# Fetching each x tile in two column halves and sharing its sum of squares between ScalarE and VectorE, in an eight-core encoder trunk

## The chip, the cores and the metric

The kernel runs on the 8 cores of one Trainium2 chip. Each core has its own engines: TensorE (PE, with its weight loads shown apart as PEld), VectorE (DVE), ScalarE (ACT), GpSimd (POOL) and SyncE (SP), and 16 DMA engines that the queues of SP, ACT and POOL share. Cores 0 to 3 are one die, 4 to 7 the other. All cores run the same program on their own tokens and talk to nobody. The metric is device microseconds of the slowest core.

## What is computed

Two layers on a stream of 1024 tokens by 1024 channels: a pooling mixer, a squared-ReLU MLP, a shared key/value projection, windowed attention, a second MLP, and RMS norms before each. The change touches only the entrance, the first RMS norm and the mixer behind it:

```python
def rms_norm(x, g):
    y = xf * lax.rsqrt(jnp.mean(xf * xf, axis=-1, keepdims=True) + EPS)
    return (y * g).astype(x.dtype)
...
hn = rms_norm(h, norm_mix_g[l])
if l < N_A_LAYERS:
    h = h + pool_mixer(hn, pool_w[l], pool_scale[l])   # trailing means minus token, then a map per group
h = h + sq_relu_mlp(rms_norm(h, norm_mlp_g[l]), w_up[l], w_down[l])
```

All is float32. The large products are made from three passes over high and low parts.

## The kernel before

Each core computes 128 tokens, and reads a halo of 64 more plus 16 of look-back. They come as two tiles `x[:, t]` of 112 tokens (partitions) by 1024 channels, with 96 new tokens each. For a tile the entrance does this:

- SP fetches `x[:, t]` (448 KB) and the table `bands` (L314, L315), for both tiles, then `pool_w` (L316, 1 MB), then the stream of weight pairs `raw` (L324, 1 MB each), all on one queue. The first five pairs are issued at once; each later pair waits until VectorE has split what lay in its slot. The weights of the whole kernel come this way.
- ACT issues the transfer of `cols` (L382) first of all: 128 rows of 75 numbers, the gains and biases of all norms.
- ACT squares all 1024 channels and one padding column that holds the epsilon, and sums them (L387) into `x_sumsq`. The sum costs a second, short instruction that reads the accumulator.
- POOL raises the sum to the power -0.5 (L341), giving `x_rstd`; VectorE scales `bands` by it (L987).
- PE has meanwhile transposed the tile (L627, eight transposes, each two passes); once `bands_r` is there it multiplies the tile with it (L638, eight matmuls). This makes the trailing means minus the token, normalised.

After both tiles, ACT and VectorE copy the result to `diff`, four chunks each, times a gain of `cols` (ACT L400 for chunks 0, 1, 4, 5; VectorE L992 for 2, 3, 6, 7). Both wait for `cols` just ahead of these copies (L397, L989) and not before. PE then multiplies `pool_w` with `diff` (L650); it waits for `pool_w`, and for the two copies of each group, chunks 0 and 1 first. VectorE adds the result to the stream (`hT`, L1004), ACT and VectorE make high and low parts (`acts`, L405 and L998), and the first MLP begins (L659 for high weights, L666 for low ones). Its first four matmuls need chunks 0 to 3 of `acts`, the next group waits for all eight.

From there on PE runs through the MLP, the projections, the attention and the second MLP, with ACT and VectorE splitting the weights piece by piece (ACT L379, VectorE L978) into a ring of nine pieces.

Nothing is scheduled by a planner: each engine runs its instructions in the order of its block, and waits on semaphores.

Of the kernel before, what the change touches and what calls it, by code (L numbers as in the profile page):

```python
# [26 lines left out]
ALU = mybir.AluOpType  # L27
ACT = mybir.ActivationFunctionType
AX = mybir.AxisListType

P = 128
CORES = 8
SEQ, D, D_FF = 1024, 1024, 4096
# [17 lines left out]
IN_T = OUT_T + LOOK  # L51
HB = 512
# [33 lines left out]
def last_in_slot(j):  # L86

    return max((i for i in range(j) if SLOTS[i] == SLOTS[j]), default=None)
# [58 lines left out]
def trunk(nc, x_tok, bands_in_ap, cols_in, pool_w_in, weights, b_v, norm_f_g, rel_bias,  # L147
          one_hot_in, ident_in, out):
    ctx = ExitStack()
    with ctx:  # L150
        def sb(name, shape, dt=F32):
            return ctx.enter_context(nc.sbuf_tensor(name, shape, dt))

        def sem(name):
            return ctx.enter_context(nc.semaphore(name))
# [17 lines left out]
        cols = sb("cols", [P, N_COLS])  # L173
        zeros = acts[:, :, :].rearrange("p c n -> p (c n)")[:, 0:WARM_N].bitcast(F32)
        ident, mean_ones = sb("ident", [P, P]), sb("mean_ones", [P, P])
        x_sumsq, x_rstd = sb("x_sumsq", [P, 2]), sb("x_rstd", [P, 2])
        mean3, inv_var3 = sb("mean3", [P, 2]), sb("inv_var3", [P, 2])
        mean4, var4, rstd4 = sb("mean4", [P, 2]), sb("var4", [P, 1]), sb("rstd4", [P, 1])
        neg_max, denom, inv_denom = (sb(n, [P, 4, 4]) for n in ("neg_max", "denom", "inv_denom"))
# [4 lines left out]
        with ExitStack() as pooling:  # L184
            def sb_pool(name, shape, dt=F32):
                return pooling.enter_context(nc.sbuf_tensor(name, shape, dt))
            sb_pool("behind", [P, FC // 3, 2 * L0])
            x = sb_pool("x", [IN_T, 2, D + 16])
# [29 lines left out]
        x_squares = [tile[0:IN_T, :, :].rearrange("p a b -> p (a b)").bitcast(BF16) for tile in (tmp_s, tmp_a)]  # L218
# [19 lines left out]
        def raw_pair(j):  # L238
            slot = SLOTS[j]
            if slot < RAW // 2:  # L240
                return raw[:, 2 * slot:2 * slot + 2, :]
            return (raw_layer1, raw_query)[slot - RAW // 2][:, :, :]
# [16 lines left out]
        def sqT_bank(b):  # L259
# [2 lines left out]
        diag_dram = nc.dram_tensor("diag_dram", [N_HEADS, CHUNK, N_DIAG], F32, kind="Internal").ap()  # L262


        x_in = [sem(f"x_in{t}") for t in range(2)]
        bands_in = [sem(f"bands_in{t}") for t in range(2)]
        cols_in_sem, pool_w_in_sem, xT_full, xT_copied = (
            sem(n) for n in ("cols_in", "pool_w_in", "xT_full", "xT_copied"))
# [1 line left out]
        raw_in = [sem(f"raw_in{i}") for i in range(RAW // 2 + len(LATE))]  # L270
        w_hi, w_lo = sem("w_hi"), sem("w_lo")
        multiplied = sem("multiplied")
        zeros_set, consts_set, x_padded, x_squared, x_rstd_done = (
            sem(n) for n in ("zeros_set", "consts_set", "x_padded", "x_squared", "x_rstd_done"))
        bands_scaled, diff_full, diff_act, diff_dve = (
            sem(n) for n in ("bands_scaled", "diff_full", "diff_act", "diff_dve"))
        pool_full, h1_done, a_hi, a_lo = (sem(n) for n in ("pool_full", "h1_done", "a_hi", "a_lo"))
# [33 lines left out]
        @block.sync  # L311
        def _(sp):
            for t in range(2):
                sp.dma_start(x[:, t, 0:D], x_tok[t]).then_inc(x_in[t], 16)  # L314
                sp.dma_start(bands[:, t, :], bands_in_ap[t]).then_inc(bands_in[t], 16)  # L315
            sp.dma_start(pool_w[:, :, :], pool_w_in).then_inc(pool_w_in_sem, 16)  # L316
            for j in range(PIECES // 2):
                if j == LATE[0]:
                    sp.wait_ge(multiplied, K0)
                elif j == LATE[1]:  # L320
                    sp.wait_ge(multiplied, V)
                elif j >= RAW // 2:
                    sp.wait_ge(w_lo, 2 * last_in_slot(j) + 2)
                sp.dma_start(raw_pair(j), weights[j].rearrange(  # L324
                    "p (e n) -> p e n", e=2)).then_inc(raw_in[SLOTS[j]], 16)
            sp.wait_ge(final_done[0], 1)
            sp.dma_start(out[:, FINAL[0]], h[:, FINAL[0]]).then_inc(out_done, 16)
            sp.wait_ge(out_done, len(FINAL) * 16)
# [39 lines left out]
        def _(act):  # L368
# [10 lines left out]
                act.activation(split[:, p % SPLIT, 0, :], raw_pair(j)[:, p % 2, :], ACT.Copy).then_inc(w_hi, 1)  # L379


            act.dma_start(cols[:, :], cols_in).then_inc(cols_in_sem, 16)  # L382
            act.wait_ge(x_padded, 1)
            act.activation(x_squares[0][:, D + 1:D + 2], x[:, 0, D:D + 1], ACT.Square)
            for t in range(2):
                act.wait_ge(x_in[t], 16)
                act.activation(x_squares[t][:, 0:D + 1], x[:, t, 0:D + 1], ACT.Square,  # L387
                               accum_out=x_sumsq[0:IN_T, t:t + 1]).then_inc(x_squared, 1)

            for i in range(4):  # L390
                t, k = i // 2, i % 2
# [25 lines left out]
            for pair in range(FC // 2):  # L417
                f = 2 * pair
# [179 lines left out]
            for e, part in enumerate(LAST[:-1]):  # L598
                act.wait_ge(h4_done, e + 1)
                if e:  # L600
                    act.wait_ge(h4_squared, e)
                act.activation(tmp_a[:, 0, 0:part.stop - part.start], h[:, part], ACT.Square, scale=D ** -0.5,
                               accum_out=mean4[:, e:e + 1]).then_inc(h4_squared, 1)
# [9 lines left out]
        def _(pe):  # L613
# [8 lines left out]

            pe.wait_ge(ident_set, 1)
            for t in range(2):
                pe.wait_ge(x_in[t], 16)
                for c in range(DC):
                    mm = pe.transpose(bank[X_T + 2 * t + c // 4][:, (c % 4) * IN_T:(c % 4 + 1) * IN_T],  # L627
                                      x[:, t, c * P:(c + 1) * P], ident[0:IN_T, 0:IN_T])
                    if c % 4 == 3:
                        mm.then_inc(xT_full, 1)  # L630
                if t == 0:
                    for _ in range(FILL):
                        pe.matmul(bank[0][:, 0:WARM_N], zeros[:, 0:P], zeros[:, :], start=True, stop=True)

                pe.wait_ge(bands_scaled, t + 1)
                for c in range(DC):
                    g = c // 2
                    mm = pe.matmul(banks[:, DIFF + g, (c % 2) * L0 + t * OUT_T:(c % 2) * L0 + (t + 1) * OUT_T],  # L638
                                   x[:, t, c * P:(c + 1) * P], bands_r[:, t, g * OUT_T:(g + 1) * OUT_T],
                                   start=True, stop=True)  # L640
                    if t:
                        mm.then_inc(diff_full, 1)
# [269 lines left out]
            for b in range(8):  # L912
# [3 lines left out]
                for m in range(4):  # L916
# [6 lines left out]
                    for cc in range(2):  # L923
                        c = 2 * m + cc
# [5 lines left out]
                    for cc in range(2):  # L930
                        c = 2 * m + cc
# [30 lines left out]
        def _(dve):  # L962
# [18 lines left out]
            dve.memset(zeros, 0.0).then_inc(zeros_set, 1)  # L981

            dve.memset(x[:, :, D:D + 1], math.sqrt(D * EPS)).then_inc(x_padded, 1)
            for t in range(2):
                dve.wait_ge(bands_in[t], 16)
                dve.wait_ge(x_rstd_done, t + 1)
                dve.tensor_scalar(bands_r[:, t, :], bands[:, t, :], x_rstd[0:IN_T, t:t + 1], math.sqrt(D),  # L987
                                  ALU.mult, ALU.mult).then_inc(bands_scaled, 1)
# [34 lines left out]
            for pair in range(FC // 2):  # L1023
                f = 2 * pair
                b = up0_banks(pair)
                t = tmp_a[:, pair % 2, 0:2 * L0].rearrange("p (a n) -> p a n", a=2)
# [287 lines left out]
```

## Time and profile before

| | |
|---|---|
| median of 2 runs | 321.79 us (311.51 and 332.08) |
| the profiled execution | 311.14 us |
| its span, slowest core (5) | 309.4 us |
| spans of the cores | 308.1 to 309.4 us |
| PE busy | 299.8 us, 97% |
| PE weight loads busy | 276.0 us, 89% |
| VectorE busy | 250.0 us, 81% |
| ScalarE busy | 218.4 us, 71% |
| GpSimd busy | 8.3 us, 3% |
| mean DMA rate | 268 GB/s |

The page shows one execution, on the slowest core. Instruction times count from the first instruction; what the measured time has beyond the span (311.14 - 309.4 = 1.7 us) lies around it. In the answers of the trace, "idle before <-releaser" is how long the engine stood idle ahead of an instruction, and what ended it. A DMA row gives the issue; the landing stands in the list of DMA issues. The two runs that were timed lie 20 us apart; in the slower, as can happen to any program on all eight cores, a die ran at a lower granted clock. The profiled execution had a granted clock of 0.99 and more on every core and agrees with the faster one.

### The profile page before, as it was taken

The numbers are of one execution on the slowest core, as the hardware profiler recorded it, in microseconds if no ns is written. First come the engines' busy times: TensorE is split into PE (matmuls) and PEld (weight loads), VectorE is DVE, ScalarE is ACT, GpSimd is POOL, SyncE is SP. The second block draws the span as 40 slices with busy tenths as digits, with TensorE's granted clock in tenths as the row PEclk, the third lists the DMA queues.
The fourth block names the chain that finished last, engine by engine and source line by source line (L and its number), as shares of the span: only waits on it lengthen the run. The fifth ranks groups of instructions, "written<-read, shape, count | busy, mean of one in ns | idle before, by whom it ended". The sixth has DMA issues, their size and how long they took to land.

```text
span 309.4 us, 4985 instructions; the slowest of 8 cores (308.1 to 309.4 us)
## 1 busy us (share of the span) xinstructions
PE 299.8 (97%) x1902; PEld 276.0 (89%) x1902; DVE 250.0 (81%) x343; ACT 218.4 (71%) x346; POOL 8.3 (3%) x23
## 2 busy tenths in 40 slices
PE   8989999999999999999999999999999999999992
PEld 4989999999999999999999889678888888999982
DVE  0497999999499977778776699888998889988744
ACT  3686778775377766666755698887999999966612
POOL 1200000010000000000002000000000000000000
PEclk9999999999999999999999999999999999999997
DMA  7999999999958899787797998299999999999601
GB/s 199 290 320 339 331 320 290 220 304 268 359 163 272 291 299 309 253 245 214 229 248 214 269 275 297 64 286 306 269 312 344 315 347 327 339 343 332 231 0 68
DMA packets 12375, 82.78 MB, mean 268 GB/s; under 512 B 1568, under 2 KB 1936, under 8 KB 2752
## 3 DMA queue, kind: packets, MB, share of 16 engines
q1 hardware_dynamic: 11456, 80.27, 82.2%
q0 software_dynamic: 608, 1.99, 3.7%
q8 instruction: 15, 0.25, 0.4%
q10 hardware_dynamic: 288, 0.20, 0.2%
q14 instruction: 8, 0.07, 0.1%
HBM read 81.15 MB, written 1.31 MB: 267 GB/s over the span
## 4 chain that ended last, share of the span: by engine, by line
issue 46%; PE 28%; DVE 14%; DMA 10%; ACT 1%; SPq 1%; POOL 0%; POOLq 0%; DVEq 0%; ACTq 0%
PE banks L659 15%; PE banks L666 9%; DMA raw<-in_weights 6%; DVE split L978 5%; DMA pool_w<-in_pool_w 3%; DVE tmp_s L1033 2%; DVE tmp_a L1029 2%; DVE sq L1038 2%; PE banks L720 1%; DVE acts L998 1%; DVE square_sum L1019 1%; PE banks L650 1%; PE banks L728 1%; PE banks L729 1%; PE banks L730 1%
## 5 line engine op out<-in xcount | busy, mean ns | idle before, releaser
L978 DVE TENSOR_TENSOR split<-raw,split 128x1024 fp32r<-128x1024 f32 x130 | 155.1, 1221 | 26.3 <-ACT split L379 26.1
L379 ACT ACTIVATE split<-raw 128x1024 fp32r<-128x1024 f32 x130 | 132.9, 1052 | 36.7 <-PE banks L666 22.6
L659 PE MATMUL banks<-acts,split 128*128 128x384 f32 x256 | 50.7, 340 | 0.9 <-DVE acts L998 0.9
L659 PE MATMUL banks<-sq,split 128*128 128x384 f32 x256 | 50.4, 339 | 0.6 <-DVE sq L1038 0.6
L659 PEld LDWEIGHTS banks<-acts,split 128*128 128x128 f32 x256 | 43.6, 189 | 1.5 <-DVE acts L998 1.2
L659 PEld LDWEIGHTS banks<-sq,split 128*128 128x128 f32 x256 | 43.0, 189 | 0.8 <-DVE sq L1038 0.8
L666 PEld LDWEIGHTS banks<-sq,split 128*128 128x128 f32 x256 | 33.0, 191 | 0.0
L666 PE MATMUL banks<-sq,split 128*128 128x192 f32 x256 | 33.0, 271 | 0.0
L666 PEld LDWEIGHTS banks<-acts,split 128*128 128x128 f32 x256 | 32.6, 191 | 0.0
L666 PE MATMUL banks<-acts,split 128*128 128x192 f32 x256 | 32.6, 271 | 0.0
L728 PE MATMUL banks<-split,sq 128*128 128x256 f32 (+1 forms) x96 | 30.5, 318 | 0.0
L730 PE MATMUL banks<-split,sq 128*128 128x256 f32 (+1 forms) x96 | 30.5, 318 | 0.0
L729 PE MATMUL banks<-split,sq 128*128 128x256 f32 (+1 forms) x96 | 30.5, 317 | 0.0
L927 PE MATMUL banks<-split,acts 128*128 128x512 f32 x64 | 25.7, 402 | 0.0
L928 PE MATMUL banks<-split,acts 128*128 128x512 f32 x64 | 25.0, 391 | 0.0
L932 PE MATMUL banks<-split,acts 128*128 128x512 f32 x64 | 19.8, 390 | 0.0
L729 PEld LDWEIGHTS banks<-split,sq 128*128 128x128 f32 x96 | 18.2, 189 | 1.5
L728 PEld LDWEIGHTS banks<-split,sq 128*128 128x128 f32 x96 | 18.0, 188 | 1.5
L730 PEld LDWEIGHTS banks<-split,sq 128*128 128x128 f32 x96 | 18.0, 188 | 1.3
L430 ACT ACTIVATE sq<-tmp_s 128x384 fp32r<-128x384 f32 x16 | 8.4, 526 | 14.0 <-DVE tmp_s L1033 14.0
L932 PEld LDWEIGHTS banks<-split,acts 128*128 128x128 f32 x64 | 12.0, 188 | 2.6
L928 PEld LDWEIGHTS banks<-split,acts 128*128 128x128 f32 x64 | 12.0, 188 | 2.3
(155 smaller groups left out, 378.6 us busy)
## 6 DMA issues: line engine op xcount, KB each, us to landing
raw<-in_weights SPq DMA_DIRECT2D x65, 1024.0 KB, 9.5
raw_layer<-in_weights SPq DMA_DIRECT2D x5, 1024.0 KB, 12.8
raw_query<-in_weights SPq DMA_DIRECT2D x4, 1024.0 KB, 11.9
pool_w<-in_pool_w SPq DMA_DIRECT2D x1, 1024.0 KB, 10.0
x<-in_x_tok SPq DMA_DIRECT2D x2, 448.0 KB, 5.6
diag_dram<-diag POOLq DMA_DIRECT2D x1, 768.0 KB, 10.5
bias<-diag_dram POOLq DMA_DIRECT2D x2, 256.0 KB, 14.6
gf_row<-in_norm_f_g POOLq DMA_DIRECT2D x1, 512.0 KB, 13.6
```

Source lines behind the costliest of these rows:

```text
L379: act.activation(split[:, p % SPLIT, 0, :], raw_pair(j)[:, p % 2, :], ACT.Copy).then_inc(w_hi, 1)
L430: act.activation(sq0[:, f:f + 2, 0:L0], tmp_s[:, pair % 2, 0:2 * L0].rearrange("p (a n) -> p a n", a=2), ACT.Copy).then_inc(up_hi, 1)
L659: pe.matmul(dst[:, 0:2 * L0], hi[:, c, :], moving[:, c, :], start=first and c == 0, stop=False)
L666: mm = pe.matmul(dst[:, 0:L0], lo[:, c, :], moving[:, c, 0:L0], start=False, stop=last and c == 7)
L728: pe.matmul(dst, x_hi, split[:, p % SPLIT, 0, w], start=start, stop=False)
L729: pe.matmul(dst, x_lo, split[:, p % SPLIT, 0, w], start=False, stop=False)
L730: return pe.matmul(dst, x_hi, split[:, p % SPLIT, 1, w], start=False, stop=stop)
L927: pe.matmul(dst, acts1[:, c, 0:TOK], hi[:, cc, :], start=c == 0, stop=False)
L928: pe.matmul(dst, acts1[:, c, TOK:2 * TOK], hi[:, cc, :], start=False, stop=False)
L932: mm = pe.matmul(dst, acts1[:, c, 0:TOK], lo[:, cc, :], start=False, stop=c == DC - 1)
L978: dve.tensor_tensor(split[:, p % SPLIT, 1, :], raw_pair(p // 2)[:, p % 2, :], split[:, p % SPLIT, 0, :].bitcast(F32), ALU.subtract).then_i ...
L1029: dve.tensor_tensor(t, banks[:, b:b + 2, 0:L0], t, ALU.add).then_inc(up_summed, 1)
```

## The change

SP fetches each x tile as two transfers of 512 columns with a semaphore each. ACT squares and sums the first half into `x_first`. VectorE then squares the second half with the padding column, and adds `x_first`, in one tensor_tensor_reduce (`square_x`); it waits for the second half, for the padding and for ACT's half. PE's transposes wait for the half that they read. The transfer of `cols` moves from ACT's first place to behind the first half square. The core of the diff:

```diff
             for t in range(2):
-                sp.dma_start(x[:, t, 0:D], x_tok[t]).then_inc(x_in[t], 16)
+                for k in range(2):
+                    half = slice(HB * k, HB * (k + 1))
+                    sp.dma_start(x[:, t, half], x_tok[t][:, half]).then_inc(x_in[t][k], 16)
                 sp.dma_start(bands[:, t, :], bands_in_ap[t]).then_inc(bands_in[t], 16)
...
-            act.dma_start(cols[:, :], cols_in).then_inc(cols_in_sem, 16)
             act.wait_ge(x_padded, 1)
-            act.activation(x_squares[0][:, D + 1:D + 2], x[:, 0, D:D + 1], ACT.Square)
+            act.activation(x_squares[0][:, D:D + 1], x[:, 0, D:D + 1], ACT.Square)
             for t in range(2):
-                act.wait_ge(x_in[t], 16)
-                act.activation(x_squares[t][:, 0:D + 1], x[:, t, 0:D + 1], ACT.Square,
-                               accum_out=x_sumsq[0:IN_T, t:t + 1]).then_inc(x_squared, 1)
+                act.wait_ge(x_in[t][0], 16)
+                act.activation(x_squares[0][:, HB * t:HB * (t + 1)], x[:, t, 0:HB], ACT.Square,
+                               accum_out=x_first[0:IN_T, t:t + 1]).then_inc(x_first_squared, 1)
+                if t == 0:
+                    act.dma_start(cols[:, :], cols_in).then_inc(cols_in_sem, 16)
...
             for t in range(2):
-                pe.wait_ge(x_in[t], 16)
                 for c in range(DC):
+                    if c % 4 == 0:
+                        pe.wait_ge(x_in[t][c // 4], 16)
...
+            def square_x(t):
+                dve.wait_ge(x_padded, 1)
+                dve.wait_ge(x_first_squared, t + 1)
+                dve.wait_ge(x_in[t][1], 16)
+                dve.tensor_tensor_reduce(x_squares[1][:, (HB + 1) * t:(HB + 1) * (t + 1)], x[:, t, HB:D + 1],
+                                         x[:, t, HB:D + 1], 1.0, x_first[0:IN_T, t:t + 1], ALU.mult, ALU.add,
+                                         x_sumsq[0:IN_T, t:t + 1]).then_inc(x_squared, 1)
+
             for t in range(2):
+                square_x(t)
                 dve.wait_ge(bands_in[t], 16)
                 dve.wait_ge(x_rstd_done, t + 1)
```

ACT's order at the entrance, before (`tmp_s` and `tmp_a` take the squares, which nobody reads):

```order
1 L382 DMA cols<-in_cols 128x75
2 L384 ACT_TABLE_LOAD
3 L384 ACTIVATE tmp_s<-x 112x1
4 L387 ACTIVATE tmp_s,x_sumsq<-x 112x1025
5 L387 ACTIVATE tmp_a,x_sumsq<-x 112x1025
6 L394 ACTIVATE hT<-banks 128x4x96 x4
7 L400 ACTIVATE diff<-banks,cols 128x192 x4
```

and after:

```order
1 L386 ACT_TABLE_LOAD
2 L386 ACTIVATE tmp_s<-x 112x1
3 L389 ACTIVATE tmp_s,x_first<-x 112x512
4 L392 DMA cols<-in_cols 128x75
5 L389 ACTIVATE tmp_s,x_first<-x 112x512
6 L398 ACTIVATE hT<-banks 128x4x96 x4
7 L404 ACTIVATE diff<-banks,cols 128x192 x4
```

The transfer of `cols` now stands behind the first half square, with one half square and four copies between it and its first reader.

SP's order, before, up to the weight pairs:

```order
1 L314 DMA x<-in_x_tok 112x1024
2 L315 DMA bands<-in_bands 112x384
3 L314 DMA x<-in_x_tok 112x1024
4 L315 DMA bands<-in_bands 112x384
5 L316 DMA pool_w<-in_pool_w 128x2048
```

and after:

```order
1 L317 DMA x<-in_x_tok 112x512 x2
2 L318 DMA bands<-in_bands 112x384
3 L317 DMA x<-in_x_tok 112x512 x2
4 L318 DMA bands<-in_bands 112x384
5 L319 DMA pool_w<-in_pool_w 128x2048
```

Two more issues stand ahead of `pool_w` and of the weights.

## Rows read from the trace of the kernel before

**Rows 1.** Waits of PE, core 5, 14 to 300 us: total, times, longest.
```profile
PE banks L659 <- DVE acts L998: 0.9, 1, 0.9
PE banks L659 <- DVE sq L1038: 0.6, 1, 0.6
PE banks L824 <- DVE neg_max L1130: 0.6, 1, 0.6
```

**Rows 2.** Span and mean granted clock of three of the eight cores.
```profile
core 2: 308.1 us, clock 0.996
...
core 4: 309.2 us, clock 0.994
core 5: 309.4 us, clock 0.995
```

**Rows 3.** Timeline of core 2: start, duration (us), then the instruction.
```profile
19.38 1.83 PE L659 MATMUL banks<-acts,split 128*128 128x384 f32 x9 [0.86 <-DVE acts L998]
```

**Rows 4.** Timeline of core 4, 0 to 24 us.
```profile
6.74 1.06 ACT L387 ACTIVATE tmp_s<-x 112x1025 bf16<-112x1025 f32 x1 [3.99 <-DMA x<-in_x_tok]
...
7.97 0.56 POOL L341 TENSOR_TENSOR x_rstd<-x_sumsq,neg_half 112x1 f32<-112x1 f32 x1 [6.41 <-ACT tmp_s L387]
...
12.45 1.56 ACT L400 ACTIVATE diff<-banks,cols 128x192 f32<-128x192 f32 x4
...
13.53 5.39 PE L650 MATMUL banks<-diff,pool_w 128*128 128x192 f32 x32
...
20.47 3.74 PE L659 MATMUL banks<-acts,split 128*128 128x384 f32 x20 [0.85 <-DVE acts L998]
```

**Rows 5.** Timeline of core 5, 0 to 24 us.
```profile
0.80 0.39 SPq L314 DMA_DIRECT2D x<-in_x_tok  x1
...
1.25 0.41 SPq L315 DMA_DIRECT2D bands<-in_bands  x1
...
9.33 0.56 POOL L341 TENSOR_TENSOR x_rstd<-x_sumsq,neg_half 112x1 f32<-112x1 f32 x1 [1.96 <-ACT tmp_a L387]
...
9.82 0.73 POOL L343 DMA_DIRECT2D rel<-in_rel_bias  x1
...
12.64 5.17 PEld L650 LDWEIGHTS banks<-diff,pool_w 128*128 128x128 f32 x32 [0.28 <-DMA pool_w<-in_pool_w]
...
23.01 1.06 ACT L379 ACTIVATE split<-raw 128x1024 fp32r<-128x1024 f32 x1 [1.07 <-DMA raw<-in_weights]
```

**Rows 6.** Timeline of core 5, two places further on.
```profile
84.45 1.06 ACT L379 ACTIVATE split<-raw 128x1024 fp32r<-128x1024 f32 x1 [5.07 <-DMA raw<-in_weights]
...
100.97 1.66 PE L659 MATMUL banks<-sq,split 128*128 128x384 f32 x8 [0.64 <-DVE sq L1038]
```

**Rows 7.** DMA issues of core 4: KB each, median us from issue to landing.
```profile
cols<-in_cols ACTq DMA_DIRECT2D x1, 37.5 KB, 6.1
...
one_hot<-in_one_hot POOLq DMA_DIRECT2D x1, 24.0 KB, 7.8
```

**Rows 8.** The same list of core 1.
```profile
cols<-in_cols ACTq DMA_DIRECT2D x1, 37.5 KB, 4.0
```

**Rows 9.** Timeline of core 5, the end: squares, products and a tensor_tensor_reduce.
```profile
301.56 0.63 ACT L602 ACTIVATE tmp_a<-h 128x512 f32<-128x512 f32 x1 [6.58 <-DVE h L1227]
301.56 0.69 DVE L1234 TENSOR_TENSOR tmp_s<-h,gf_row 128x512 f32<-128x512 f32 x1
...
302.69 0.42 DVE L1234 TENSOR_TENSOR tmp_s<-h,gf_row 128x256 f32<-128x256 f32 x1
...
304.06 0.48 DVE L1232 CUSTOM_DVE_ANT_0 tmp_a<-h,mean 128x256 f32<-128x256 f32 x1
...
304.64 0.65 POOL L364 TENSOR_TENSOR rstd<-var,neg_half 128x1 f32<-128x1 f32 x1 [125.31 <-DVE var L1232]
```

**Rows 10.** DMA queues on the page: packets, MB, share of 16 engines' span.
```profile
q10 hardware_dynamic: 288, 0.20, 0.2%
```

More of the change, by code:

```diff
@@ L175, in trunk @@
         ident, mean_ones = sb("ident", [P, P]), sb("mean_ones", [P, P])
-        x_sumsq, x_rstd = sb("x_sumsq", [P, 2]), sb("x_rstd", [P, 2])
+        x_sumsq, x_first, x_rstd = sb("x_sumsq", [P, 2]), sb("x_first", [P, 2]), sb("x_rstd", [P, 2])
         mean3, inv_var3 = sb("mean3", [P, 2]), sb("inv_var3", [P, 2])
@@ L262, in trunk @@
         diag_dram = nc.dram_tensor("diag_dram", [N_HEADS, CHUNK, N_DIAG], F32, kind="Internal").ap()
-        x_in = [sem(f"x_in{t}") for t in range(2)]
+        x_in = [[sem(f"x_in{t}_{k}") for k in range(2)] for t in range(2)]
         bands_in = [sem(f"bands_in{t}") for t in range(2)]
@@ L272, in trunk @@
         multiplied = sem("multiplied")
-        zeros_set, consts_set, x_padded, x_squared, x_rstd_done = (
-            sem(n) for n in ("zeros_set", "consts_set", "x_padded", "x_squared", "x_rstd_done"))
+        zeros_set, consts_set, x_padded, x_first_squared, x_squared, x_rstd_done = (
+            sem(n) for n in ("zeros_set", "consts_set", "x_padded", "x_first_squared", "x_squared",
+                             "x_rstd_done"))
         bands_scaled, diff_full, diff_act, diff_dve = (
```

## The prediction

> **What bounds the kernel now.** I read PE's waits first, since PE is busy for 97% of the span. From 14 us to 300 us PE of core 5 waits three times, 2.1 us in all [rows 1]: once at the first MLP's second group of matmuls, once for `sq` of VectorE, once in the attention. So the kernel is a short entrance and then 289 us in which PE hardly stops. Then I read the spans beside the start of that second MLP group, core by core. Core 2 starts it at 19.38 and ends at 308.1, core 4 starts it at 20.47 and ends at 309.2 [rows 2 to 4]: the difference is 288.7 us in both. A microsecond won or lost at the entrance is thus a microsecond of the span, and nothing later takes it up. Core 5 is the exception: it ends at 309.4 [rows 2] although its `pool_w` stage began at 12.64, 0.9 us ahead of core 4's 13.53 [rows 4, 5]. It loses part of its lead at 100.97, where PE waits 0.64 us for VectorE [rows 6]; ACT had waited 5.07 us for a weight pair until 84.45 [rows 6] and VectorE had not caught up. The change can thus only be worth what it moves in the first 20 us, and the core that matters is the one whose x comes latest, core 4, unless core 5's late weights stay ahead of it.
>
> **What sets the entrance.** In core 4 it is the first x tile: ACT starts its square at 6.74, after 3.99 us of waiting for the tile; POOL starts at 7.97 [rows 4]. From there bands, eight matmuls, eight transposes and eight matmuls follow with PE closed up until the `pool_w` stage at 13.53 [rows 4]. ACT's copies to `diff` start at 12.45 [rows 4], four in 1.56 us, so 0.39 apart. The first two are done some 0.8 us after the start, at 13.25, 0.3 us before PE is free. That is all the slack `cols` will have. In core 5 the stage waits 0.28 us for `pool_w` instead [rows 5], so there an earlier x wins nothing at all.
>
> **The change part by part.** I work it out on core 4.
>
> The sum of squares. Before, from the start of the square to POOL's start: 7.97 - 6.74 = 1.23 us [rows 4]. After, behind the second half: a tensor_tensor_reduce of 513 columns. The trace has one of 256 columns, which starts at 304.06, and POOL starts behind it at 304.64, 0.58 us later [rows 9]. A product of 512 columns takes 0.69 and one of 256 takes 0.42 [rows 9], so 257 more columns cost 0.27; that makes 0.85 us. If its time grew in proportion instead it would be 0.58 x 513/256 = 1.16 us. I take 0.85, since every other VectorE row has a fixed part. The gain is then 1.23 - 0.85 = 0.38 us, at the proportional bound 0.07.
>
> The Trainium skill (Vector Engine (DVE) Microarchitecture Reference, section 7, Points that are easy to get wrong) says that a scalar-tensor-tensor form with two SBUF sources that are not bf16 runs at half throughput. Read on this operation, it would double the 1.05 ns per column of the plain product, and give 0.58 + 0.54 = 1.12 us and a gain of 0.11. But 256 columns at that rate would alone take 0.54 us, and the row has 0.48 [rows 9], so the trace speaks against it here.
>
> But VectorE also waits for ACT's half. A square of 512 columns takes 0.63 [rows 9] where 1025 take 1.06 [rows 4], so start to the next engine's start is 1.23 - 0.43 = 0.80 us. Only if the first half lands 0.8 us or more ahead of the second is that hidden. The two issues on SP are 0.45 us apart (0.80 and 1.25 for x and bands [rows 5]); I take this as the lead of the first half, as both go through the same engines. Then VectorE starts 0.35 us after the second half has landed, and the gain is 0.38 - 0.35 = 0.03. With a lead of 0.8 us it is 0.38. I take 0.1 us. The bounds are a loss of 0.3 (proportional cost, lead 0.45) and a gain of 0.4.
>
> The second half's landing. Before, the tile took 112 rows; now it is 224 half rows. The queue with the smallest packets spent 0.2% of 16 x 309.4 us on 288 packets [rows 10], 34 ns each. As 7 more packets per DMA engine and tile, this bounds the cost at 0.24 us if it all were fixed cost; below it is nothing, as the same bytes move. I take nothing. The second half is issued 0.45 us later than the whole tile was, but the 5 us and more from issue to landing leave it time, with the first half's bytes moving in between; if it did land 0.45 us later, the gain of 0.1 would turn into a loss of 0.3.
>
> `pool_w` and the weights are issued two issues later, 2 x 0.45 = 0.9 us. I cost it at nothing, since the bytes of x and bands in front of them keep the DMA engines busy. If that cover were gone, core 5, where `pool_w` is waited for, would start its stage at 13.5 and end at 310.3, and the weight pair at 84.45 would be later too. The half waits of PE's transposes and VectorE's wait for the padding cost nothing, because PE is at its warm-up matmuls then and the padding is written at the start.
>
> The move of `cols`. It now leaves behind the first half square. In core 4 the half lands at 6.74 - 0.45 = 6.3, and the square ends at 7.0. On POOL a DMA issue behind a computation starts as this ends (9.33 + 0.56 = 9.89, issue at 9.82 [rows 5]), so I take 7.0; ACT could issue as early as 6.3. Landing took 6.1 us in core 4 and 4.0 in core 1 at the start of the kernel [rows 7, 8], among the 4 KB rows of x. The nearest transfer of this size issued among the 8 KB rows of the weights is `one_hot`, 7.8 us in core 4 [rows 7], though from POOL's queue. I take core 4's own 6.1: it lands at 13.1. ACT's copies start there and not at 12.35, two take 0.8, and with the hop to PE the `pool_w` stage starts at 14.0 and not at 13.43. Against 13.53 now it is 0.5 us late. VectorE's own copies start at the same time, and PE needs them only behind four matmuls, so they cost nothing more. Bounds: 4.0 us gives a landing at 11.0 and no wait, 7.8 gives 14.8, a stage at 15.7 and 2.2 us lost.
>
> **The sum.** Core 4: 309.2 + 0.5 = 309.7 us. Core 5: its entrance runs 0.9 us ahead of core 4's, `cols` would land at about 12, and its stage starts within 0.3 us of now, so 309.4 to 309.7. With the 1.7 us around the span, 309.7 becomes 311.4 us. It stands against the profiled execution's 311.14, not against the median of 321.79: that is the middle of two runs, of which the other lies at 311.51.
>
> **The rivals.**
>
> `cols` lands in time. If ACT issues at 6.3, or landing takes under 5.3 us, the copies never wait and only the shorter square counts: core 4 ends 0.1 to 0.4 us sooner, at 308.8 to 309.1. Core 5 stays at 309.4 because of `pool_w` and its late weight pair. The time is 310.8 to 311.1, I say 311.0. For it: core 1's 4.0 us. Against it: core 4's 6.1 at a time when fewer bytes were queued. The Trainium skill (DMA: Bandwidth & Descriptors, Queues, rings and completion order) says that each DMA engine takes turns between the queues packet by packet, several descriptors in one turn; by that rule the eight rows of `cols` per engine would wait for one or two turns only. It would put the time here at 311.0 too; `one_hot`'s 7.8 us does not look like it.
>
> `cols` is as slow as `one_hot`, 7.8 us. Then 2.2 us are lost in core 4, and the time is 313.3. For it: the load at that moment is that of the weights. Against it: POOL's queue is not ACT's.
>
> The other side: `cols` gets its turn only behind the weight pairs issued before it. The place is the wait ahead of the `diff` copies in every core. It decides (2% is 6.2 us) once the landing takes 11.9 us: the stage must then start at 13.5 + 6.2 = 19.7, so `cols` must land at 18.9, 11.9 us after 7.0. Behind the third pair, for which ACT waits until 23.01 [rows 5], the stage would start at 23.9 and the time be 321.5. Against it: `one_hot` is a small transfer issued beside the same pairs, and it landed in 7.8 us.
>
> Late transfers: if the extra issues and packets push the stream back by 0.5 to 0.9 us, core 5's wait at 100.97 grows by as much and the time is 311.6 to 312.1.
>
> **How the numbers follow.** The forecast (`cols` is last at the entrance in the late cores, 0.2 to 1 us lost) has 0.50; `cols` in time 0.25; `cols` like `one_hot` 0.12; late transfers 0.08; behind the weights 0.02; what I have not thought of 0.03. The likeliest time is 311.4 us. The range takes in a gain of 0.4 in the late cores with core 5's stall gone as well (308.8 less 0.3 of spread, plus 1.7: 310.2) and the 7.8 us of `one_hot` (313.3). Faster or slower by over 2%, about what a measurement of this kernel can tell from no change, is nearly ruled out: 0.01 and 0.02, and 0.97 for within 2%.
>
> **What would show it.** ACT's first `diff` copy has idle time ended by the DMA of `cols` in the cores where x is late, core 4 first, and the `pool_w` stage there starts near 14. `cols` is issued near 7 in core 4 and takes 5.5 to 7 us. The tensor_tensor_reduce takes 0.75 us and its start is set by ACT's half and not by the DMA. The span less the start of the second MLP group stays at 288.7 us. Wrong would be: no wait for `cols` anywhere, or a span that does not follow the entrance.

## The result, and the profile after

The changed kernel takes 317.74 us as the median of 11 runs, 316.87 us in the profiled execution, against 311.14 us in the profiled execution before. Undisturbed runs against undisturbed runs the ratio is 1.0148, with a 95% interval of 1.01 to 1.0196: 1.5% slower. The forecast was 311.4 us, a loss too small to be measured; the time lies outside its range of 310.2 to 313.3 us. In some executions of most versions one or more pairs of cores ran at a lower granted clock than the rest, mostly near 0.91, and mostly needed 330 us or more, so the ratios leave these executions out, and "undisturbed" is said below of the other runs and cores.

| | before | after |
|---|---|---|
| profiled execution | 311.14 us | 316.87 us |
| span, slowest core | 309.4 us (core 5) | 315.0 us (core 7) |
| spans of the cores | 308.1 to 309.4 us | 309.6 to 315.0 us |
| second MLP group starts, slowest core of the entrance | 20.47 us (core 4) | 25.13 us (core 7) |
| span less that start | 288.7 us | 289.9 us |

PE's waits in core 7 from 14 to 310 us, the answer to [rows 1], have a new first line. Total, times, longest:

```profile
PE banks L655 <- issue: 3.2, 1, 3.2
PE banks L664 <- DVE acts L1012: 0.9, 1, 0.9
PE banks L829 <- DVE neg_max L1144: 0.6, 1, 0.6
```

The spans and granted clocks, the answer to [rows 2]:

```profile
core 1: 314.9 us, clock 0.983
...
core 4: 312.1 us, clock 0.997
core 5: 310.0 us, clock 0.996
core 6: 309.6 us, clock 0.999
core 7: 315.0 us, clock 0.992
```

And the timeline of core 7, where [rows 4] stood for the slowest entrance before:

```profile
3.57 0.43 SPq L319 DMA_DIRECT2D pool_w<-in_pool_w  x1
...
4.35 0.63 ACT L389 ACTIVATE tmp_s<-x 112x512 bf16<-112x512 f32 x1 [2.05 <-DMA x<-in_x_tok]
4.36 0.41 ACTq L392 DMA_DIRECT2D cols<-in_cols  x1
...
6.07 0.56 POOL L344 TENSOR_TENSOR x_rstd<-x_sumsq,neg_half 112x1 f32<-112x1 f32 x1 [4.51 <-DVE x_sumsq L993]
...
11.22 2.02 PE L643 MATMUL banks<-bands_r,x 112*128 112x96 f32 x16 [0.60 <-DVE bands_r L1001]
15.63 1.36 ACT L404 ACTIVATE diff<-banks,cols 128x192 f32<-128x192 f32 x4 [4.49 <-DMA cols<-in_cols]
16.46 7.12 PE L655 MATMUL banks<-diff,pool_w 128*128 128x192 f32 x32 [3.22 <-issue]
23.28 0.99 PE L664 MATMUL banks<-acts,split 128*128 128x384 f32 x4
25.13 5.13 PE L664 MATMUL banks<-acts,split 128*128 128x384 f32 x28 [0.86 <-DVE acts L1012]
```

Three things are to be seen. First, the transfer of `cols` is issued at 4.36, as soon as the first half of x is there, and ACT waits 4.49 us for it until 15.63. PE has nothing to do between 13.24 and 16.46. Its wait is booked as "issue", but it is the copies to `diff` that are late. The list of DMA issues of core 7 has the time to landing:

```profile
cols<-in_cols ACTq DMA_DIRECT2D x1, 37.5 KB, 11.2
```

Second, the 32 passes of the `pool_w` stage take 7.12 us, where they took 5.39 before [rows 4]. In core 1 the stage takes 8.43 us. The stretches of core 0, whose stage also takes 7.12 us after a gap of 3.29 us, show the cause. The columns are the stretch, its length, busy time of PE, PEld, DVE, ACT and POOL, then the granted clock, the DMA share and GB/s:

```profile
12.00:16.00 4.00, 0.71 (x8) 0.58 (x6) 0.83 (x3) 0.83 (x3) 0.00 (x0) 1.00 0.96 305
...
17.00:20.00 3.00, 3.00 (x11) 3.00 (x10) 1.53 (x4) 1.15 (x3) 0.00 (x0) 0.50 0.99 353
...
21.00:23.00 2.00, 2.00 (x15) 2.00 (x14) 2.00 (x7) 1.99 (x4) 0.00 (x0) 1.00 1.06 336
```

The granted clock is 0.50, the 1.2 GHz level, for the three microseconds from 17 to 20, after PE had stood idle from 12.7 to 16, and then 1.00 again. Four cores (0, 1, 2, 7) had such a fall, all with gaps of 1.84 to 3.29 us; cores 3 and 4, with gaps of 0.79 and 1.32 us, kept the full clock. The Trainium skill (TensorE: Matmul & The Clock Gate, Part 1) names these two levels and says that an idle array is put on the lower; the rows of the four cores agree.

Third, behind the second MLP group core 7 needs 315.0 - 25.13 = 289.9 us, and every core needs 289.7 to 289.95, where it was 288.7 before in seven of eight. So 1.1 us are lost where the change touches no instruction.

Core 7 against core 4 before, in sum: 2.9 us later at the `pool_w` stage (16.46 against 13.53), 1.7 us in the stage (7.12 against 5.39), 1.1 us behind it. That is 5.7 us, and the spans differ by 315.0 - 309.2 = 5.8.

### The profile page after: what moved, and what is told of

Same layout as the page of the kernel before. It is cut to its first block, busy times and chain, and to the rows that moved or that the text cites. A ratio compares the mean times of both kernels' runs of the same rounds, so it can differ in the third digit from the quotient of the medians.

```text
span 315.0 us, 4993 instructions; the slowest of 8 cores (309.6 to 315.0 us)
## 1 busy us (share of the span) xinstructions
PE 302.5 (96%) x1902; PEld 278.7 (88%) x1902; DVE 251.8 (80%) x347; ACT 218.1 (69%) x346; POOL 8.3 (3%) x23
## 4 chain that ended last, share of the span: by engine, by line
PE 51%; issue 41%; DMA 3%; DVE 2%; SPq 1%; POOL 0%; POOLq 0%; ACT 0%
PE banks L664 29%; PE banks L671 18%; DMA pool_w<-in_pool_w 3%; PE banks L655 1%; PE banks L725 1%; DVE acts L1012 1%; PE banks L733 1%; PE banks L734 1%; PE banks L735 1%; SPq L317 1%; PE banks L726 0%; DVE hT L1018 0%; SPq L318 0%; POOL rstd L365 0%; POOLq L150 0%
```

## The experiments

The theory after reading the trace had three terms: `cols` is late because on its way it stands behind what SP issued before it; the wait lowers TensorE's clock; and the new tile `x_first`, 8 bytes, moves every tile declared behind it. Rivals were that the halves themselves cost, that any small transfer is slow beside the weights, and that the rest is noise.

**Undo the move of `cols`.**

```diff
+            act.dma_start(cols[:, :], cols_in).then_inc(cols_in_sem, 16)
             act.wait_ge(x_padded, 1)
...
-                if t == 0:
-                    act.dma_start(cols[:, :], cols_in).then_inc(cols_in_sem, 16)
```

> The changed kernel with one thing undone: the transfer of cols is again ACT's first issue. My theory: the late cols is what costs, so the copies to diff no longer wait for it, the pool_w stage starts at 12.3 to 13.6 us in every core, TensorE's granted clock stays at its upper level, and the time falls from about 317 us to 311 to 312.5 us; about 1.1 us stays, since the span less the start of the second MLP group is 289.8 us in the changed kernel and 288.7 before. Rival: the halves themselves cost (more issues ahead of pool_w, smaller packets), then the stage still starts past 14 us in several cores and the time is 314 us or more.

The `pool_w` stage started at 12.51 to 13.37 us in all eight cores and took 5.4 to 5.5 us, as at the full clock, and no core waited for `cols`. Core 1, timeline:

```profile
0.81 0.41 ACTq L385 DMA_DIRECT2D cols<-in_cols  x1
11.72 1.56 ACT L403 ACTIVATE diff<-banks,cols 128x192 f32<-128x192 f32 x4
12.79 5.39 PE L654 MATMUL banks<-diff,pool_w 128*128 128x192 f32 x32
...
19.74 5.13 PE L663 MATMUL banks<-acts,split 128*128 128x384 f32 x28 [0.85 <-DVE acts L1011]
```

The rest, as I call the span less the start of the second MLP group, stayed long: 289.8 and 290.0 us in the two undisturbed cores, whose spans were 310.1 and 309.7 us. There is no ratio for this run, so the 311 to 312.5 us that I expected of the whole chip were not tested. In this profile the entrance's loss is the move of `cols` and not the halves; what the halves cost by themselves is seen further down.

**Do the move of `cols` alone**, on the kernel before, with whole tiles.

```diff
-            act.dma_start(cols[:, :], cols_in).then_inc(cols_in_sem, 16)
...
                                accum_out=x_sumsq[0:IN_T, t:t + 1]).then_inc(x_squared, 1)
+                if t == 0:
+                    act.dma_start(cols[:, :], cols_in).then_inc(cols_in_sem, 16)
```

> The kernel before with one thing done: whole x tiles, sum of squares on ACT alone, but the cols transfer issued behind the first square. My theory: the transfer of ACT's queue is started only after SP's transfers that were issued before it, pool_w and weight pairs among them; the whole tile lands 1 to 2.5 us later than the first half, so more of SP's weight pairs stand ahead of cols, it lands at 14 to 19 us, and the time is 316 to 321 us with the TensorE clock at its lower level for some us in most cores. Rival (what cols waits for is fixed work of x, bands and pool_w only, or the halves' extra issues make it late): it lands at 12 to 14 us, and the time is 311.5 to 314 us.

Its undisturbed runs took 316.39 and 316.5 us. Its profiled execution is 5.3 us above the one before, where the changed kernel's 5.7 us less the 1.1 us behind the entrance are 4.6: the move of `cols` alone is enough for the whole loss at the entrance. Core 4, timeline:

```profile
5.15 0.38 ACTq L389 DMA_DIRECT2D cols<-in_cols  x1
...
15.51 1.35 ACT L401 ACTIVATE diff<-banks,cols 128x192 f32<-128x192 f32 x4 [4.40 <-DMA cols<-in_cols]
16.34 7.12 PE L651 MATMUL banks<-diff,pool_w 128*128 128x192 f32 x32 [3.98 <-issue]
```

The time is as expected, at the lower end, but not its course: I had `cols` land up to 19 us where the tile is late. It was issued at 4.4 to 5.7 us, behind three to five weight pairs, and the copies began at 14.8 to 15.5 us in every core, no later than with an issue at 4.1 to 4.4. So the later pairs issued ahead of it do not add to its wait. All eight `pool_w` stages ran at the lower clock for a part (7.12 to 8.40 us). The rest was 288.7 to 288.85 us.

**Hold back SP.** The changed kernel, with `pool_w` and the weights issued behind ACT's half square.

```diff
+            sp.wait_ge(x_first_squared, 1)
             sp.dma_start(pool_w[:, :, :], pool_w_in).then_inc(pool_w_in_sem, 16)
```

> The changed kernel with one wait added on SP: pool_w, and all weights behind it, are issued only when ACT's first half square is done, so cols is always issued ahead of them. cols itself is issued as in the changed kernel, at 3.5 to 4.4 us. My theory: cols is late because transfers issued before it on SP's queue are served first, pool_w and weight pairs; with them behind it, it lands by 9.5 us in every core, the copies to diff do not wait for it, the pool_w stage starts at 12.5 to 13.8 us and the time is 312 to 313 us (the 1.1 us of the addresses stay). Rival: cols is slow because it takes turns with large transfers whatever their order, then it still lands at 11 us or later in most cores.

`cols` was issued at 3.55 to 4.08, as in the changed kernel, and landed 5.6 to 6.9 us later, not 8.4 to 11.2. No core waited for it. Core 1, timeline:

```profile
4.08 0.38 ACTq L393 DMA_DIRECT2D cols<-in_cols  x1
4.83 0.35 SPq L320 DMA_DIRECT2D pool_w<-in_pool_w  x1
...
11.69 1.56 ACT L405 ACTIVATE diff<-banks,cols 128x192 f32<-128x192 f32 x4
13.45 5.47 PE L656 MATMUL banks<-diff,pool_w 128*128 128x192 f32 x32 [0.53 <-DMA pool_w<-in_pool_w]
```

The landing in the list of core 1, against 11.2 in core 7 of the changed kernel:

```profile
cols<-in_cols ACTq DMA_DIRECT2D x1, 37.5 KB, 6.1
```

The spans of cores 0 to 4 were 309.6 to 310.3 us. Core 5 had 312.3 for another reason: its second x tile was late, PE idled 1.48 us ahead of its matmuls, and ran them and the stage behind them partly at the lower clock. This tells the order apart from mere company: the same small transfer beside the same large ones, issued at the same time, is 2 to 5 us faster if they are issued behind it.

**Put x_first elsewhere** in the changed kernel, behind the last tile, with `cols` left late.

```diff
-        x_sumsq, x_first, x_rstd = sb("x_sumsq", [P, 2]), sb("x_first", [P, 2]), sb("x_rstd", [P, 2])
+        x_sumsq, x_rstd = sb("x_sumsq", [P, 2]), sb("x_rstd", [P, 2])
...
         sq0 = sb("sq0", [P, FC, 2 * L0], F32R)
+        x_first = sb("x_first", [P, 2])
```

> The changed kernel with x_first declared behind the last tile, so no other tile moves. My theory: the span less the start of the second MLP group is 288.7 us again, the entrance is as in the changed kernel (cols lands at 12 to 16 us, pool_w stage up to 16.5 us), the time is 315 to 316.5 us, 1.1 us below the changed kernel. Rival: 289.8 us stay.

Undisturbed runs: 315.83, 314.85, 314.82 us, two of them just below the 315 to 316.5 that I expected. The rest was 288.6 to 288.8 us in all eight cores. By chance core 3 had its x early and issued `cols` ahead of `pool_w`:

```profile
3.23 0.38 ACTq L393 DMA_DIRECT2D cols<-in_cols  x1
3.56 0.43 SPq L320 DMA_DIRECT2D pool_w<-in_pool_w  x1
...
11.42 1.56 ACT L405 ACTIVATE diff<-banks,cols 128x192 f32<-128x192 f32 x4
...
19.44 5.13 PE L665 MATMUL banks<-acts,split 128*128 128x384 f32 x28 [0.85 <-DVE acts L1013]
```

It landed 6.0 us after its issue and was not waited for; core 1 of the same execution issued it at 4.29, and it landed after 11.5 us. Its span was 313.9 us against core 3's 308.1. The two landings:

```profile
cols<-in_cols ACTq DMA_DIRECT2D x1, 37.5 KB, 6.0
cols<-in_cols ACTq DMA_DIRECT2D x1, 37.5 KB, 11.5
```

Between the two it is not a clean step. Issued within 0.07 us of `pool_w`, on either side, `cols` took 6.2 to 9.9 us in the profiles of all versions that issue it there.

Cores 4 and 5 of this execution also show that the length of a gap does not settle what the clock does. Both had 1.25 us; in core 4 the stage then ran partly at the lower clock, in core 5 it did not:

```profile
14.24 7.12 PE L656 MATMUL banks<-diff,pool_w 128*128 128x192 f32 x32 [1.25 <-issue]
...
14.54 5.44 PE L656 MATMUL banks<-diff,pool_w 128*128 128x192 f32 x32 [1.25 <-issue]
```

**The tile alone**, unused, in the kernel before, of 8 bytes and of three larger sizes. The diff is that of 8 bytes.

```diff
-        x_sumsq, x_rstd = sb("x_sumsq", [P, 2]), sb("x_rstd", [P, 2])
+        x_sumsq, x_first, x_rstd = sb("x_sumsq", [P, 2]), sb("x_first", [P, 2]), sb("x_rstd", [P, 2])
```

> The kernel before with nothing but an unused tile x_first of 8 bytes per partition declared where the change declares it, so every tile behind it (x, sq0, sq1 and others) lies 8 bytes further. No instruction changes. My theory: the 1.1 us by which the changed kernel is longer behind the entrance comes from these addresses; the span less the start of the second MLP group goes from 288.7 to 289.8 us, the matmuls of the down projection from 338 to 341 ns, and the time from 311.4 to 312.5 us. Rival (it comes from the order or timing of the changed entrance): 288.7 and 338 ns stay.

> The kernel before with an unused tile of 64 bytes per partition, not 8, in the place of x_first. My theory: what costs is where a tile starts within a 64-byte line, so 64 bytes change nothing: the span less the start of the second MLP group is 288.7 us and the matmuls of the down projection take 338 ns. Rival: any shift, or the larger total, costs; then 289.8 us and 341 ns as with 8 bytes.

> The kernel before with an unused tile of 256 bytes per partition in the place of x_first. 8 and 64 bytes both gave 289.9 us behind the entrance and 341 ns per matmul of the down projection. My theory: the matmul's moving operand (1536 bytes per row, a multiple of 256) costs more where its start is off a 256-byte boundary; 256 bytes keep it where it was, so 288.7 us and 338 ns. Rival: any shift of the tiles, or a larger total, costs: 289.9 us and 341 ns.

> The same with 128 bytes. If the boundary that counts is 128 bytes or less this is 288.7 us and 338 ns; since 64 bytes cost, I expect it only if the boundary is 128, else 289.9 us and 341 ns. Rival: any shift costs, then 289.9 us too.

| unused tile, bytes | rest, undisturbed cores, us | 384-column matmul of the down projection, ns |
|---|---|---|
| none (before) | 288.6 to 288.8 (core 5: 289.7) | 338 |
| 8 | 289.9 | 341 |
| 64 | 289.85 to 290.4 | 341 |
| 128 | 287.9 (core 3: 288.1, core 2: 289.8) | 338 |
| 256 | 288.6 to 288.9 | 338 |

With 8 bytes, core 0, the group of the down projection's high weights (busy us, mean ns):

```profile
L659 PE MATMUL banks<-sq,split 128*128 128x384 f32 x256 | 50.9, 341 | 0.0
```

With 128 bytes, core 1, the same and one group of the last projection:

```profile
L659 PE MATMUL banks<-sq,split 128*128 128x384 f32 x256 | 50.4, 338 | 0.0
...
L730 PE MATMUL banks<-split,sq 128*128 128x256 f32 x64 | 17.7, 276 | 0.0
```

In the kernel before, core 2, the latter is slower by 3 ns:

```profile
L730 PE MATMUL banks<-split,sq 128*128 128x256 f32 x64 | 17.8, 279 | 0.0
```

So the 1.1 us come from where the tiles lie; the group of the down projection shown gives 0.5 to 0.6 of them. The size of the total is ruled out, since 256 bytes cost nothing. My guess for 64 bytes fell, and 128 bytes gave neither of the two values that I had named. The pattern of 8, 64, 128 and 256 fits a position within 256 bytes, though four sizes don't prove the period.

The 0.8 us that 128 bytes win are not the address alone. In core 2 of the same execution the last projection is as slow as ever, and its rest is 289.8 us, with a wait of 0.6 us for VectorE besides:

```profile
L730 PE MATMUL banks<-split,sq 128*128 128x256 f32 x64 | 17.9, 280 | 0.0
```

All cores run the same program with the tiles at the same places, so something else must also decide between 276 and 280 ns. What it is stays open.

**Is 128 bytes a faster kernel, and do the terms add?** The kernel before with the 128-byte tile, timed, and the changed kernel with `x_first` made 128 bytes wide where it stands.

```diff
-        x_sumsq, x_first, x_rstd = sb("x_sumsq", [P, 2]), sb("x_first", [P, 2]), sb("x_rstd", [P, 2])
+        x_sumsq, x_first, x_rstd = sb("x_sumsq", [P, 2]), sb("x_first", [P, 32]), sb("x_rstd", [P, 2])
```

> The kernel before with the unused tile of 128 bytes, timed. In its profile five undisturbed cores had 287.9 us behind the start of the second MLP group, 0.8 us less than before. My theory: this shows in the time, which falls by 0.5 to 0.8 us against the kernel before on the same chip (ratio 0.997 to 0.9985). Rival: the entrance scatters by a microsecond from run to run and from core to core and the slowest core hides it, ratio 0.999 to 1.001.

> The changed kernel with x_first made 128 bytes wide where it stands, so the tiles behind it lie 128 bytes further and not 8. My theory: addresses and entrance are independent; the late cols stays as it is (landing 12 to 16 us), and the span less the start of the second MLP group is 287.9 us and not 289.8, so the time is 1.9 us below the changed kernel's 316 to 317.7, at 314 to 315.8 us. Rival: 128 bytes helps only the kernel before; 288.7 us or more.

The first came out at a ratio of 1.0005, interval 0.9968 to 1.0041. The rest was 287.9 to 288.3 us in five cores, but 288.8 to 289.4 in three: cores 3 and 6 had the 280 ns in the last projection, core 0 a wait of 1.0 us for VectorE. Core 6 also reached the second MLP group only at 21.01. What is won in the matmuls does not show in the time, though the interval leaves room for the 0.5 to 0.8 us that I expected. The second had a ratio of 1.0114, 1.0068 to 1.0161, median 315.33 us. Its rest was 287.9 in four cores, 288.2 to 288.8 in the others, and its `cols` late as ever (the copies started at 13.5 to 15.0 us in six cores). The three cores with 288.7 and 288.8, the slowest among them, again had 280 ns. So the late `cols` and the place of the tiles act beside each other, and the full 1.9 us came back in four cores only.

**Keep PE busy in the wait.** The changed kernel with matmuls of zeros ("fillers"), into a bank that nobody reads then, ahead of the `pool_w` stage.

```diff
+            pe.wait_ge(xT_copied, 4)
+            for _ in range(5):
+                pe.matmul(bank[7][:, 0:WARM_N], zeros[:, 0:P], zeros[:, :], start=True, stop=True)
             pe.wait_ge(pool_w_in_sem, 16)
```

> The changed kernel with five matmuls of zeros (bank 7, read by nobody) on PE ahead of the pool_w stage, some 3.3 us, so PE is not idle while cols is late. My theory: part of the loss is TensorE's clock, which is granted at its lower level for 3 to 6 us after PE stood idle for 1.8 us or more; with PE busy the granted clock stays at its upper level and the pool_w stage takes 5.4 us in every core instead of 7.1 to 8.4. Cores with cols at 15 us then reach the second MLP group at 22.8 to 23.3 us instead of 24.6 to 25.1, and the slowest core's span is 312.5 to 313.5 us. Rival (the lower clock comes from something else, such as load of all cores): it falls with PE busy as well, and nothing is won.

Core 1, timeline: the fillers, the late copies, the stage, and the second MLP group.

```profile
13.42 3.42 PE L650 MATMUL banks<-acts 128*128 128x384 f32 x10
15.53 1.36 ACT L404 ACTIVATE diff<-banks,cols 128x192 f32<-128x192 f32 x4 [4.00 <-DMA cols<-in_cols]
...
16.67 5.36 PE L658 MATMUL banks<-diff,pool_w 128*128 128x192 f32 x32
...
23.59 5.13 PE L667 MATMUL banks<-acts,split 128*128 128x384 f32 x28 [0.86 <-DVE acts L1015]
```

`cols` is as late as in core 7 of the changed kernel (15.53 against 15.63), the stage starts as late, but takes 5.36 us and not 7.12, and the second group starts at 23.59 and not at 25.13. In the four undisturbed cores (0, 1, 4, 5) the stage took 5.36 us each. Their spans were 312.5 to 313.7 us, close to the 312.5 to 313.5 that I expected of the slowest core. The clock is thus a term of its own, 1.7 us and more where PE had idled. The fillers have a price too: in cores 0 and 5 `cols` was there for copies at 14.0 and 14.3, but the fillers, at 3.42 us, held the stage back until 16.8.

**Both costs undone**: `cols` first and `x_first` at the end, so only the halves and the shared squares are left, run twice; and the same with `cols` issued behind ACT's table load.

> The changed kernel with both costs undone: cols is ACT's first issue again and x_first lies behind the last tile. What is left is the two halves of x and the shared sum of squares. My theory: the pool_w stage starts at 12.3 to 13.4 us as in the kernel before, bounded by PE's own matmuls and the landing of pool_w, the rest is 288.7 us, and the time is that of the kernel before within 0.5 us (ratio 0.998 to 1.002). Rival: the halves bring forward the entrance by up to 0.5 us in the slowest core, ratio 0.997 or less.

> The kernel with cols first and x_first at the end again, beside the others on one chip, for a comparison of its time. My theory: within 0.5 us of the kernel before (ratio 0.998 to 1.002); its profile gave entrances of 19.7 to 21.2 us at the second MLP group, where the kernel before has 19.4 to 20.5 us. Rival: ratio 0.997 or less.

```diff
             act.activation(x_squares[0][:, D:D + 1], x[:, 0, D:D + 1], ACT.Square)
+            act.dma_start(cols[:, :], cols_in).then_inc(cols_in_sem, 16)
```

> The changed kernel with x_first behind the last tile and the cols transfer issued behind ACT's table load and its one-column square, at about 2.6 us: behind the issues of both x tiles' first transfers, ahead of pool_w (3.6 us). My theory: what counts is only that it is issued ahead of pool_w, so it lands by 9.5 us and is not waited for; the first halves of x land at 3.5 to 4.3 us as in the changed kernel, not 0.5 us later as with cols first, the pool_w stage starts at 12.3 to 13.4 us, bounded by PE and by pool_w, and the time is within 0.5 us of the kernel before (311 to 312 us). Rival: it is late here too, landing past 11 us, and the time is 312.5 us or more.

The second and the third have one undisturbed run each, 314.45 and 314.69 us, and the first none. That is too few for a ratio, but neither came near the 311 to 312 us that I expected. In the profile of the first the undisturbed cores had spans of 308.3 to 309.9 us, with a rest of 288.6 to 288.7 us. The entrance can be compared in all cores: the second MLP group started at 19.65 to 21.23 us in the first and at 19.73 to 20.73 in the second, against 19.38 to 20.47 before. Nothing is gained there. In the third, ACT issued `cols` at 1.39, not at 2.6 as I had thought, since the issue does not wait for the square that stands ahead of it. It landed after 3.2 to 4.5 us. But core 7 shows what the halves risk:

```profile
7.39 2.02 PE L643 MATMUL banks<-bands_r,x 112*128 112x96 f32 x16
11.66 3.42 PE L643 MATMUL banks<-bands_r,x 112*128 112x96 f32 x16 [1.48 <-DVE bands_r L1001]
...
14.87 7.36 PE L655 MATMUL banks<-diff,pool_w 128*128 128x192 f32 x32
```

The first tile was ready early, the second was not, and PE idled between them for 1.48 us and then ran both stages at the lower clock for the most part, without `cols` being late at all.

The spans of all executions say that this is not one odd core. In these three runs 10 of 78 undisturbed cores had spans of 311.4 to 312.8 us, each with a mean granted clock of 0.993 or less; of the kernel before, on the same chip, 1 of 146 lay above 311.3 us. At that share I estimate that two executions in three have at least one such core among their eight, and it sets the time: 312.5 and 312.7 us are the slowest cores of the executions of 314.45 and 314.69. So the halves seem to cost the chip some 3 us in many executions, even with `cols` first and the tile at the end. That this comes from PE idling between the tiles is shown in core 7 above, and in core 5 of the run with SP held back; for the other cores, which have no trace, it is argued.

No version that I ran is shown to beat the kernel before.

## Why the prediction was wrong, point by point

**The frame held.** The kernel is an entrance and a long stretch in which PE hardly waits, and the span follows the entrance core by core. The changed kernel's spans follow it too. Only the constant moved: I wrote that it would stay at 288.7 us, and it became 289.8. I had costed a tile declaration at nothing without saying so. It was a term of the sum left out, 1.1 us, shown by the tile alone.

**The step that failed is the landing of `cols`.** The mechanism, ACT's copies waiting for `cols`, was the forecast, but both numbers in it were wrong. I put the issue at 7.0, behind a half that lands 0.45 us ahead of the other. It was at 3.5 to 4.4: the half lands far earlier than the whole did, and ACT issues the transfer at the square's start (4.35 and 4.36 in core 7), not at its end; the row of POOL that I leaned on did not carry over. I put the time to landing at 6.1 us with a bound of 7.8, from `one_hot` on POOL's queue. It was 8.4 to 11.2. The two errors run against each other: the issue came some 3 us sooner, the landing took 2 to 5 us longer. For core 4 I had 7.0 + 6.1 = 13.1 us; it was 4.11 + 10.2 = 14.3, and 15.6 in core 7. That this lies near the 14.8 us of the rival with `one_hot`'s 7.8 us is luck, as that rival had both parts wrong as well. The bound was no bound: `one_hot` is on another queue, and I had held what speaks for a line behind SP's transfers to be a rival of 0.02 only because `one_hot` did not stand in one. By the runs that rival had the right kind of mechanism and the wrong size. A `cols` issued 0.3 us ahead of `pool_w` landed in 6.0 us; one issued at 4.1 to 4.4, behind it and the first weight pair, lands in 10.2 to 11.5 us. With an issue at 5.7, behind all five pairs, it landed at 14.7, so it does not wait for all five. What decides is whether `pool_w` and the first pair are issued ahead of it: 3.23 against 4.29 us in two cores of one execution, and the held-back `pool_w`.

The rule of the Trainium skill that I weighed (DMA: Bandwidth & Descriptors, Queues, rings and completion order: each DMA engine takes turns between queues) would have brought `cols` in time; the rows went the other way. The same section of the Trainium skill also says that SP and ACT own a ring each, but no descriptor generator of their own, and that a semaphore's increment lands only after every earlier write of its DMA engine. Either could put a transfer of ACT behind SP's earlier ones. No run here shows which of them it is, or whether it is either.

**What each term is worth.** The forecast had the `pool_w` stage of the slowest core 0.5 us late. It was 2.9 us late, which alone gives, by an estimate from core 4 of the kernel before, 309.2 + 2.9 + 1.7 = 313.8 us, just outside the range. The clock's 1.7 us and the tile's 1.1 us, both at nothing in the sum, bring it to 316.6.

**A term that I did not have: the clock.** I let a wait of PE cost its own length. Here it cost 1.7 us on top in three cores and 3.0 in core 1.

**The sum of squares** was sized well. The tensor_tensor_reduce took 0.756 us, and from its start to POOL's was 0.84 to 0.86 us, as taken from the fixed part and the slope; in proportion would have been 1.16. In core 4 the group reads (busy us, mean ns, then the idle time ahead):

```profile
L993 DVE CUSTOM_DVE_ANT_0 tmp_a<-x,x_first 112x513 bf16<-112x513 f32 x2 | 1.5, 756 | 6.5 <-ACT tmp_s L389 3.6 <-DMA x<-in_x_tok 2.8
```

The half rate of the Trainium skill's rule for two SBUF sources (Vector Engine (DVE) Microarchitecture Reference, section 7), read on this operation, did not show: by it I had worked out 1.12 us from start to start. But my 0.45 us of lead was wrong. For the first tile VectorE waited for ACT in three cores, and in five for the second half, which came 1.3 to 1.9 us behind the first; so my sign that its start would be set by ACT held in three cores only. The first tile's `x_rstd` began at 5.8 to 6.4 us and not at 5.8 to 8.0, a gain of 1.0 us in the mean and more than my bound of 0.4. Part of it is that `cols` no longer went ahead of x: with `cols` first it began at 5.9 to 7.0. It was worth nothing, because the second tile's began at 9.5 to 10.7 us against 9.1 to 10.4: I had followed the first tile only, as if the second came along.

**`pool_w` and the weights, two issues later,** cost little and not quite nothing: with `cols` first, the stage waited for `pool_w` 0.3 us in one core, and 0.7 us in core 5 of the run with both costs undone, which was that run's latest at the second MLP group (21.23).

**Core 5's late weight pair** did not show in the changed kernel; its rest was 289.8 as everywhere.

## What to carry to other kernels

Count for every small transfer what was issued before it on the other hardware queue, not only on its own; 37.5 KB behind transfers of 1 MB took 11.5 us to land, and 6.0 ahead of them. A transfer that a later stage needs is issued before the bulk; taken from the front to make room for something else, it wants a reader far away. A new tile, however small, goes behind the last one, or the addresses of all others are part of the change. And a new wait of TensorE is priced with the slower matmuls that may follow it: here 1.7 us and more, beside waits of 1.3 to 4.0. Bringing forward the first of two inputs opens such a wait if the second stays where it was.

## What the runs showed of the hardware that I had not expected

- A transfer of ACT's queue is held up by SP's that were issued before it: 5.6 to 6.9 us to landing with `pool_w` held back behind it, 8.4 to 11.2 us with `pool_w` ahead or abreast of it, the issue of `cols` being at 3.5 to 4.4 us in both.
- ACT issued a DMA that stands behind an ACTIVATE at the start of this one, 0.01 us apart, where the ACTIVATE waited for its tile. Where it waited for the table load only, the DMA went ahead of it (1.39 against 2.10 us).
- The matmuls depend on where the tiles lie: 338 or 341 ns in the down projection for a shift of 8 to 256 bytes, 1.1 us over the kernel. With 128 bytes the last projection took 276 ns, and 0.8 us were won, in most cores, but 280 in others of the same execution.
- The granted clock fell to 0.50 behind gaps of PE of 1.25 to 3.98 us, but not behind each: gaps of 2.09 us (a core with `x_first` at the end) and 2.46 us (a core with it widened) left it at the full level, and of two cores with a gap of 1.25 us it fell in one.
